# Hybrid encoder layer on eight cores: the tail's h1 transposed by a DMA, the gate product two turns behind

## Chip, cores and metric

One Trainium2 chip, all eight cores, one program. Time is device microseconds of the slowest core. Each core has TensorE (PE), VectorE (DVE), ScalarE (ACT), GpSimd (POOL), SyncE (SP, which only starts DMAs here) and 16 DMA engines.

## The reference, cut to what matters

```python
y_s = jax.nn.gelu(y_s)
y_s = y_s * jax.nn.sigmoid(y_s @ w_glu + b_glu)
y_s = y_s * jax.nn.silu(z_s)
mix = jnp.concatenate([y_s, y_n], axis=-1) @ w_out     # y_n: neighbourhood attention, gated
h = h + rms_norm(mix, norm_post)                       # this h is "h1" below
e = rms_norm(p @ w_ple, ple_norm)
h = h + jax.nn.sigmoid(h @ w_ple_gate) * e
```

Batch 4, sequence 8192, model width 1024. Each core has half a sequence, 4096 tokens. Products are in bf16 with float32 sums; x, h1 and the output are float32.

## The kernel before

Four blocks run one after the other: `block_u` (SSM input projection), `block_m` (scan, attention projections), `block_a` (attention) and `block_t`, the tail, which holds all that the reference lines above compute. Between blocks all engines meet. The change touches `block_t` alone.

The tail works through 32 turns t, each for 128 tokens, and GLU work runs five turns ahead (`LEAD = 5`): the loop starts at t = -5, and item n = t + 5 is one quarter (column tile ct = n % 4) of token group j = n // 4 of 512 tokens. Every engine has its program written out in order; engines meet only at semaphores, and an instruction that waits holds back all behind it on its engine. In turn t:

- TensorE: output product `("out", t)` (L1585, 16 matmuls, PSUM banks 0 and 1; for a new token group it needs four items of `mix`); the transposes `("trn", t-1)` of h1b (L1594, 8, bank 6); PLE product `("ple", t)` (L1604, 4, banks 2 and 3); GLU product `("glu", n)` (L1615, 4, bank 7); gate product `("gate", t-1)` (L1625, 16, banks 4 and 5).
- ScalarE: Square of the output product with its row sum (L1541); GELU of y, item n+4 (L1530); Tanh of z (L1547); Square of the PLE product (L1552); Tanh of the GLU product (L1557); h1b, the bf16 copy of h1 (L1562), which waits for h1; Tanh of the gate product (L1567).
- VectorE: `gate_e(t-2)`, et = (sg+1)*et (L1635); the copy of the transposed h1b from PSUM into h1T (L1646); h1 = out * rs1 * norm (L1656); h1 += x (L1661); et = ple * rs2 * norm (L1666); three products of the GLU item (L1675, L1678, L1683), of which the last is `mix`.
- GpSimd: rs1 from the sum of squares (L1514, then L1516), rs2 likewise, then `fin`, the addition et + h1 of turn t-2 (L1520).
- SyncE: loads of y and z for a token group every fourth turn, x for turn t+2 (`loadx`), the store of turn t-3.

GELU items end with turn 22 (n + 4 = 31) and GLU items with turn 26 (n = 31). `Banks.take` gives a key its PSUM bank and counts how often a bank has been emptied; `wait_empty` waits for that count. VectorE empties the banks of `out` and `ple` by an `engine_nop` behind a wait for its own product:

```python
e.wait_ge(s["h1"], 2 * t + 1)
B.emptied(k, q.engine_nop())
```

Of the kernel before, what the change touches and what calls it, by code (L numbers as in the profile page):

```python
# [6 lines left out]
F32 = mybir.dt.float32  # L7
# [1407 lines left out]
LEAD = 5  # L1415


def block_t(c, P, X):

    nc, dr, B = c.nc, c.dr, c.banks  # L1420
    with ExitStack() as st:
# [6 lines left out]
        h1 = [sbt(nc, st, "h1_%d" % i, [128, D], F32) for i in range(3)]  # L1428
        et = [sbt(nc, st, "et%d" % i, [128, D], F32) for i in range(4)]
# [8 lines left out]
        ident = sbt(nc, st, "ident", [128, 128], BF16)  # L1438
        d_id = c.loads("ident")
# [3 lines left out]
        d_out = [c.loads("out%d" % i) for i in range(4)]  # L1443
        names = ("set", "gelu", "tz", "yz", "mix", "sq1", "sq2", "rs1", "rs2", "h1", "h1b", "e", "sg", "et", "fin")
        s = {n: c.sem("t_" + n) for n in names}

        for t in range(-LEAD, 33):
            if 0 <= t < 32:
                B.take(("out", t), 0)
            if t >= 1:  # L1450
                B.take(("trn", t - 1), 6)
            if 0 <= t < 32:
                B.take(("ple", t), 2)
            if t < 32 - LEAD:
                B.take(("glu", t + LEAD), 7)
            if t >= 1:
                B.take(("gate", t - 1), 4)

        def sp_prog(q):
            e = c.sp.on(q)  # L1460
            loady(q, 0)
            d_id_start(q)
# [6 lines left out]
            for t in range(35):  # L1469
# [18 lines left out]
        def d_id_start(q):  # L1488
            d_id.start(q.dma_start(out=h1[0][:, 0:128], in_=dr["cst"][:, C_ID:C_ID + 128]))
# [12 lines left out]
        def pool_prog(q):  # L1502
# [3 lines left out]
            e.settle(q.tensor_scalar(out=bh[:], in0=X.bglu[:], scalar1=0.5, scalar2=None, op0=ALU.mult))  # L1506
            d_id.wait(e, 0)
            q.tensor_copy(out=ident[:], in_=h1[0][:, 0:128]).then_inc(s["set"], 1)
            for t in range(34):
# [7 lines left out]
                if t >= 2:  # L1517
                    u = t - 2
                    e.wait_ge(s["et"], u + 1)
                    q.tensor_tensor(out=et[u % 4][:], in0=et[u % 4][:], in1=h1[u % 3][:], op=ALU.add).then_inc(s["fin"], 1)  # L1520

        def act_prog(q):
# [12 lines left out]
            for t in range(-LEAD, 33):  # L1535
# [34 lines left out]
        def pe_prog(q):  # L1570
            e = c.pe.on(q)
            for t in range(-LEAD, 33):
                if 0 <= t < 32:
# [4 lines left out]
                    B.wait_empty(e, k)  # L1578
                    for h in range(2):
# [8 lines left out]
                if t >= 1:  # L1588
                    k = ("trn", t - 1)
                    e.wait_ge(s["set"], 1)  # L1590
                    e.wait_ge(s["h1b"], t)
                    B.wait_empty(e, k)
                    for kt in range(8):
                        ins = q.transpose(out=B.b16(k)[:, 128 * kt:128 * kt + 128],  # L1594
                                          in_=h1b[(t - 1) % 2][:, 128 * kt:128 * kt + 128], identity=ident[:])
                    B.filled(k, ins)
                if 0 <= t < 32:
# [3 lines left out]
                    B.wait_empty(e, k)  # L1601
                    for h in range(2):
# [257 lines left out]
```

## Time and profile before

| | |
|---|---|
| median of three runs | 1288.52 us (1285.23 to 1292.25) |
| profiled execution, its own time | 1293.81 us |
| its span (slowest core, core 2) | 1292.3 us |
| spans of the eight cores | 1270.1 to 1292.3 us |
| mean granted TensorE clock, core 2 | 0.910 of full speed |
| busy, share of the span: PE, DVE, ACT, POOL | 79%, 71%, 50%, 19% |
| tail | from about 941 us to the end of the span |

Shares of busy time are means over stages with different limits, so what the change is worth is to be read from the tail alone. Times in the rows are microseconds from the start of the span; a matmul group that the records hold incompletely has a smaller count (x15 for 16). In a row of the timeline the bracket holds the idle time of that engine before the instruction, and who ended it.

### The profile page before, as it was taken

The page shows a single profiled execution, that of the slowest core. Times are in us where ns is not written, and L with a number is a line of the kernel's source. Part 1 is how long each engine was busy: PE and PEld are TensorE (multiplying, and loading weights), DVE is VectorE, ACT ScalarE, POOL GpSimd, SP SyncE. Part 2 cuts the span into 40 slices and gives each one's busy share as a digit, 9 for nine tenths or more (in the row PEclk, how much of TensorE's full clock was granted, in tenths as well). Part 3 has the DMA queues.
Part 4 walks back from the last instruction along what each step waited for, and adds up shares of the span by engine and source line. Part 5 has one row for each costly group of instructions (what it writes and reads, how often), then busy time and mean ns, then how long its engine had stood idle before and what let it go on. Part 6 is the DMA issues. An engine that isn't in the chain of part 4 may idle for free. (4 is left out here: it accounts for less than half of the span.)

```text
span 1292.3 us, 21651 instructions; the slowest of 8 cores (1270.1 to 1292.3 us)
## 1 busy us (share of the span) xinstructions
PE 1022.0 (79%) x6639; PEld 511.0 (40%) x6736; DVE 922.4 (71%) x1359; ACT 640.0 (50%) x1007; POOL 242.5 (19%) x261
## 2 busy tenths in 40 slices
PE   2878998556589888898898826677749998999885
PEld 0323443223245454454454413344414444444442
DVE  0376989447577887787776416789947889888984
ACT  1443553103244544454445257799845655655442
POOL 2000000010000000000000003345512544545433
PEclk9889999787799999999999957789959999999998
DMA  9965997966424444345234295777153444442331
GB/s 170 177 108 104 192 193 164 189 139 139 106 82 107 117 153 107 93 114 164 84 104 126 92 312 119 158 211 213 34 128 111 127 139 151 131 147 99 98 115 65
DMA packets 87135, 173.92 MB, mean 135 GB/s; under 512 B 17776, under 2 KB 58864, under 8 KB 82672
## 3 DMA queue, kind: packets, MB, share of 16 engines
q1 hardware_dynamic: 80256, 128.10, 31.4%
q0 software_dynamic: 6768, 44.44, 21.0%
q8 instruction: 57, 0.93, 0.3%
q14 instruction: 54, 0.44, 0.1%
HBM read 153.76 MB, written 61.08 MB: 166 GB/s over the span
## 5 line engine op out<-in xcount | busy, mean ns | idle before, releaser
L1374 DVE TENSOR_TENSOR sb_E<-sb_E,sb_x 128x1024 bf16<-128x1024 bf16 (+3 forms) x128 | 118.5, 968 | 55.2 <-ACT sb_E L1296 54.7
L1625 PE MATMUL ps<-sb_wgate,sb_h1T 128*128 128x512 bf16 x500 | 116.4, 383 | 18.3 <-DVE sb_h1T L1646 16.5
L401 PE MATMUL ps<-sb_x,sb_wu 128*128 128x512 bf16 x468 | 110.3, 391 | 20.3 <-DVE sb_ust L436 19.3
L1296 ACT ACTIVATE sb_E<-ps 128x1024 bf16<-128x1024 f32 (+5 forms) x144 | 108.5, 810 | 21.3 <-PE ps L1319 20.7
L1319 PE MATMUL ps<-sb_Qb,sb_Kb 64*128 64x256 bf16 (+3 forms) x544 | 54.1, 276 | 67.0 <-ACT sb_E L1296 30.7
L1260 POOL TENSOR_TENSOR sb_mixn<-sb_nz,sb_rd 128x512 bf16<-128x512 f32 (+1 forms) x36 | 73.1, 2031 | 126.2 <-DVE sb_nz L1398 126.1
L1345 PE MATMUL ps<-sb_E,sb_Vb 128*64 128x256 bf16 (+4 forms) x1088 | 84.1, 276 | 7.6 <-DVE sb_E L1374 4.4
L1520 POOL TENSOR_TENSOR sb_et<-sb_et,sb_h 128x1024 f32<-128x1024 f32 x32 | 87.8, 2745 | 11.2 <-DVE sb_et L1635 11.2
L863 PE MATMUL ps<-sb_x,sb_wk 128*128 128x512 bf16 x279 | 73.2, 408 | 13.8 <-PEq L578 13.0
L1625 PEld LDWEIGHTS ps<-sb_wgate,sb_h1T 128*128 128x128 bf16 x512 | 48.4, 98 | 85.7 <-issue 33.3
L401 PEld LDWEIGHTS ps<-sb_x,sb_wu 128*128 128x128 bf16 x480 | 48.0, 100 | 80.8 <-issue 28.0
L1562 ACT ACTIVATE sb_h1b<-sb_h 128x1024 bf16<-128x1024 f32 x32 | 33.9, 1059 | 84.4 <-DVE sb_h L1661 84.4
L401 PE MATMUL ps<-sb_x,sb_wz 128*128 128x512 bf16 x252 | 61.5, 401 | 15.6 <-DVE sb_ust L436 15.4
L1585 PE MATMUL ps<-sb_wout,sb_mixn 128*128 128x512 bf16 x250 | 66.7, 387 | 2.5 <-DVEq L1659 2.2
L863 PE MATMUL ps<-sb_x,sb_wn 128*128 128x512 bf16 x241 | 67.7, 425 | 0.8
L358 ACT ACTIVATE sb_sq<-sb_x 128x2048 bf16<-128x2048 bf16 x32 | 59.2, 1899 | 17.4 <-DMA sb_x<-xs 17.4
L1585 PE MATMUL ps<-sb_wout,sb_x 128*128 128x512 bf16 x249 | 65.9, 384 | 0.5 <-ACT sb_h1b L1562 0.2
L1661 DVE TENSOR_TENSOR sb_h<-sb_h,sb_xo 128x1024 f32<-128x1024 f32 x32 | 61.3, 1914 | 6.9 <-DVE sb_h L1656 6.9
L861 PE MATMUL ps<-sb_wv,sb_x 128*128 128x512 bf16 x271 | 65.5, 379 | 0.8
L1345 PEld LDWEIGHTS ps<-sb_E,sb_Vb 128*64 128x64 bf16 x1088 | 50.2, 120 | 36.6 <-issue 34.6
L830 ACT ACTIVATE sb_Ts<-ps 128x384 bf16<-128x384 f32 x64 | 29.7, 490 | 70.5 <-PE ps L947 70.5
L1541 ACT ACTIVATE sb_junk<-ps 128x1024 bf16<-128x1024 f32 x32 | 32.8, 1024 | 52.5 <-PE ps L1585 52.2
(203 smaller groups left out, 2096.1 us busy)
## 6 DMA issues: line engine op xcount, KB each, us to landing
sb_xo<-xo SPq DMA_DIRECT2D x32, 512.0 KB, 4.0
out<-sb_et SPq DMA_DIRECT2D x32, 512.0 KB, 2.9
sb_x<-xs POOLq DMA_DIRECT2D x15, 1024.0 KB, 11.9
sb_x<-xn POOLq DMA_DIRECT2D x9, 1024.0 KB, 8.9
u_d<-sb_ust SPq DMA_DIRECT2D x128, 64.0 KB, 5.7
sb_Ub<-u_d SPq DMA_DIRECT2D x32, 256.0 KB, 4.9
v_d<-sb_Vs SPq DMA_DIRECT2D x9, 768.0 KB, 7.0
sb_Vb<-v_d SPq DMA_DIRECT2D x9, 768.0 KB, 7.9
```

The lines of the kernel that those rows point to most:

```text
L358: q.activation(out=sq[s % 2][:, 4 * h:4 * h + 4, :], in_=xb[s % NX][:, 4 * h:4 * h + 4, :], func=AF.Square).then_inc(s_sq, 1)
L401: ins = q.matmul(B.pair(k)[:, (ct % 2) * 512:(ct % 2) * 512 + 512], lhsT=w[:, kt, ct * 128:(ct + 1) * 128], rhs=x[:, kt, :], start=(kt == ...
L861: ins = q.matmul(B.f32(k), lhsT=x[:, kt, cs], rhs=wv[:, kt, :], start=(kt == 0), stop=(kt == 7))
L863: ins = q.matmul(B.f32(k), lhsT=W[nm][:, kt, cs], rhs=x[:, kt, :], start=(kt == 0), stop=(kt == 7))
L1260: q.tensor_tensor(out=X.mixn[:, hp, :].rearrange("p (j c r) -> p j c r", j=8, c=8)[:, :, :, r0:r0 + nr], in0=nz[m % 2][:, 0:64 * nr].rearr ...
L1296: B.emptied(k, q.activation(out=E[n % NE][:, 0:2 * m].rearrange("p (h m) -> p h m", h=2), in_=B.pair(k).rearrange("p (h m) -> p h m", h=2) ...
L1345: ins = q.matmul(ps[rows, o0:o0 + c7], lhsT=lhsT, rhs=E[n % NE][:, x0:x0 + c7], start=(n % 4 == 0 and kb == 0), stop=(n % 4 == 3 and kb == ...
L1374: q.tensor_tensor(out=ev, in0=ev, in1=tv, op=ALU.mult).then_inc(s_prob, 1)
L1520: q.tensor_tensor(out=et[u % 4][:], in0=et[u % 4][:], in1=h1[u % 3][:], op=ALU.add).then_inc(s["fin"], 1)
L1585: ins = q.matmul(B.pair(k)[:, 512 * h:512 * h + 512], lhsT=lhsT, rhs=X.wout[:, (kt + 4) % 8, 512 * h:512 * h + 512], start=(kt == 0), stop ...
L1625: ins = q.matmul(B.pair(k)[:, 512 * h:512 * h + 512], lhsT=h1T[(t - 1) % 2][:, kt, :], rhs=X.wgate[:, kt, 512 * h:512 * h + 512], start=(k ...
L1661: q.tensor_tensor(out=h1[t % 3][:], in0=h1[t % 3][:], in1=xo[t % 3][:], op=ALU.add).then_inc(s["h1"], 1)
```

## The change

- The eight transposes on TensorE, their PSUM bank, the identity and the copy on VectorE go. Instead SyncE starts one DMA transpose of h1b (128x1024 bf16) into h1T in each turn, once h1b of the turn before is there and the gate product that read this h1T buffer is done.
- The gate product comes two turns behind the output product instead of one, and all that follows it (Tanh, `gate_e`, `fin`, the store) one turn later. The loop gets one more turn, 34 instead of 33. There are five buffers of h1 instead of three and six of et instead of four.
- The banks of `out` and `ple` are no longer counted; TensorE waits for the semaphore of VectorE's products L1656 and L1666 of the turn before. The two nops and VectorE's waits for its own products ahead of them go (the one ahead of L1661 stays, since L1661 needs it).
- The GLU product alternates between banks 6 and 7.

```diff
+NH = 5
+NO = 6
 def block_t(c, P, X):
-        ident = sbt(nc, st, "ident", [128, 128], BF16)
+        d_trn = [c.loads("trn%d" % i) for i in range(2)]
-        for t in range(-LEAD, 33):
+        for t in range(-LEAD, 34):
             if 0 <= t < 32:
-                B.take(("out", t), 0)
-            if t >= 1:
-                B.take(("trn", t - 1), 6)
+                B.take(("out", t), 0, 0)
             if 0 <= t < 32:
-                B.take(("ple", t), 2)
+                B.take(("ple", t), 2, 0)
             if t < 32 - LEAD:
-                B.take(("glu", t + LEAD), 7)
-            if t >= 1:
-                B.take(("gate", t - 1), 4)
+                B.take(("glu", t + LEAD), 6 + (t + LEAD) % 2)
+            if t >= 2:
+                B.take(("gate", t - 2), 4)
         def sp_prog(q):
...
+                if 1 <= t < 33:
+                    u = t - 1
+                    e.wait_ge(s["h1b"], u + 1)
+                    if u >= 2:
+                        B.wait_full(e, ("gate", u - 2))
+                    d_trn[u % 2].start(q.dma_start_transpose(out=h1T[u % 2][:], in_=h1b[u % 2][:]))
...
-                if t >= 3:
-                    e.wait_ge(s["fin"], t - 2)
-                    d_out[(t - 3) % 4].start(q.dma_start(out=dr["out"][t - 3], in_=et[(t - 3) % 4][:]))
+                if t >= 4:
+                    e.wait_ge(s["fin"], t - 3)
+                    d_out[(t - 4) % NO].start(q.dma_start(out=dr["out"][t - 4], in_=et[(t - 4) % NO][:]))
         def pool_prog(q):
...
-                if t >= 2:
-                    u = t - 2
+                if t >= 3:
+                    u = t - 3
                     e.wait_ge(s["et"], u + 1)
-                    q.tensor_tensor(out=et[u % 4][:], in0=et[u % 4][:], in1=h1[u % 3][:], op=ALU.add).then_inc(s["fin"], 1)
+                    q.tensor_tensor(out=et[u % NO][:], in0=et[u % NO][:], in1=h1[u % NH][:], op=ALU.add).then_inc(s["fin"], 1)
         def act_prog(q):
...
                     e.wait_ge(s["h1"], 2 * t + 2)
                     if t >= 2:
-                        B.wait_full(e, ("trn", t - 2))
-                    q.activation(out=h1b[t % 2][:], in_=h1[t % 3][:], func=AF.Copy).then_inc(s["h1b"], 1)
-                if t >= 1:
-                    k = ("gate", t - 1)
+                        d_trn[t % 2].wait(e, t // 2 - 1)
+                    q.activation(out=h1b[t % 2][:], in_=h1[t % NH][:], func=AF.Copy).then_inc(s["h1b"], 1)
+                if t >= 2:
+                    k = ("gate", t - 2)
                     B.wait_full(e, k)
...
         def pe_prog(q):
...
                     B.wait_empty(e, k)
+                    if t >= 1:
+                        e.wait_ge(s["h1"], 2 * t - 1)
...
-                if t >= 1:
-                    k = ("trn", t - 1)
-                    e.wait_ge(s["set"], 1)
-                    e.wait_ge(s["h1b"], t)
-                    B.wait_empty(e, k)
-                    for kt in range(8):
-                        ins = q.transpose(out=B.b16(k)[:, 128 * kt:128 * kt + 128],
-                                          in_=h1b[(t - 1) % 2][:, 128 * kt:128 * kt + 128], identity=ident[:])
-                    B.filled(k, ins)
...
                     B.wait_empty(e, k)
+                    if t >= 1:
+                        e.wait_ge(s["e"], t)
...
-                if t >= 1:
-                    k = ("gate", t - 1)
+                if t >= 2:
+                    k = ("gate", t - 2)
                     X.d["wgate"].wait(e, 0)
-                    B.wait_read(e, ("trn", t - 1))
+                    d_trn[t % 2].wait(e, t // 2 - 1)
                     B.wait_empty(e, k)
...
         def dve_prog(q):
...
-            for t in range(-LEAD, 34):
-                if t >= 2:
-                    gate_e(t - 2)
-                if 1 <= t < 33:
-                    k = ("trn", t - 1)
-                    B.wait_full(e, k)
-                    if t >= 3:
-                        B.wait_full(e, ("gate", t - 3))
-                    B.emptied(k, q.tensor_copy(out=h1T[(t - 1) % 2][:].rearrange("p a b -> p (a b)"), in_=B.b16(k)))
+            for t in range(-LEAD, 35):
+                if t >= 3:
+                    gate_e(t - 3)
...
-                    if t >= 3:
-                        e.wait_ge(s["fin"], t - 2)
+                    if t >= NH:
+                        e.wait_ge(s["fin"], t - NH + 1)
...
                     e.wait_ge(s["h1"], 2 * t + 1)
-                    B.emptied(k, q.engine_nop())
                     d_xo[t % 3].wait(e, t // 3)
...
-                    e.wait_ge(s["e"], t + 1)
-                    B.emptied(k, q.engine_nop())
```

## Rows read from the trace of the kernel before

**Rows 1.** Windows of the tail: busy time of each engine, granted clock, DMA share, GB/s.

```profile
1098.00:1192.00 94.00, 91.53 (x470) 42.91 (x480) 82.13 (x81) 56.76 (x90) 46.35 (x50) 1.00 0.37 129
...
1192.00:1242.00 50.00, 44.73 (x231) 20.68 (x234) 43.63 (x38) 24.66 (x39) 21.49 (x25) 1.00 0.34 103
```

**Rows 2.** Timeline, VectorE: L1656 of turns 0, 22, 27 and 31 (start, duration).

```profile
973.42 1.28 DVE L1656 SCALAR_TENSOR_TENSOR sb_h<-ps,sb_rr,sb_npost 128x1024 f32<-128x1024 f32 x1 [5.31 <-POOL sb_rr L1516]
...
1183.33 1.28 DVE L1656 SCALAR_TENSOR_TENSOR sb_h<-ps,sb_rr,sb_npost 128x1024 f32<-128x1024 f32 x1 [0.33 <-POOL sb_rr L1516]
...
1233.44 1.28 DVE L1656 SCALAR_TENSOR_TENSOR sb_h<-ps,sb_rr,sb_npost 128x1024 f32<-128x1024 f32 x1 [0.33 <-POOL sb_rr L1516]
...
1270.24 1.28 DVE L1656 SCALAR_TENSOR_TENSOR sb_h<-ps,sb_rr,sb_npost 128x1024 f32<-128x1024 f32 x1 [0.32 <-POOL sb_rr L1516]
```

**Rows 3.** Timeline, turns 7 and 8; in brackets idle time and its releaser.

```profile
1038.50 1.28 DVE L1656 SCALAR_TENSOR_TENSOR sb_h<-ps,sb_rr,sb_npost 128x1024 f32<-128x1024 f32 x1 [0.40 <-POOL sb_rr L1516]
...
1039.98 1.23 DVE L1661 TENSOR_TENSOR sb_h<-sb_h,sb_xo 128x1024 f32<-128x1024 f32 x1 [0.20 <-DVE sb_h L1656]
1040.33 3.10 POOL L1520 TENSOR_TENSOR sb_et<-sb_et,sb_h 128x1024 f32<-128x1024 f32 x1
...
1045.57 1.02 ACT L1541 ACTIVATE sb_junk<-ps 128x1024 bf16<-128x1024 f32 x1 [2.24 <-PE ps L1585]
1045.63 1.22 DVE L1635 SCALAR_TENSOR_TENSOR sb_et<-sb_sg,sb_et 128x1024 f32<-128x1024 bf16 x1
...
1046.84 0.19 POOL L1514 TENSOR_SCALAR sb_rr<-sb_ss 128x1 f32<-128x1 f32 x1 [3.41 <-ACT sb_junk L1541]
...
1047.91 1.28 DVE L1656 SCALAR_TENSOR_TENSOR sb_h<-ps,sb_rr,sb_npost 128x1024 f32<-128x1024 f32 x1 [0.46 <-POOL sb_rr L1516]
```

**Rows 4.** Timeline, turn 9, the first long one.

```profile
1054.92 1.02 ACT L1541 ACTIVATE sb_junk<-ps 128x1024 bf16<-128x1024 f32 x1 [2.18 <-PE ps L1585]
...
1056.20 0.56 POOL L1514 TENSOR_SCALAR sb_rr<-sb_ss 128x1 f32<-128x1 f32 x1 [2.84 <-ACT sb_junk L1541]
...
1057.64 1.28 DVE L1656 SCALAR_TENSOR_TENSOR sb_h<-ps,sb_rr,sb_npost 128x1024 f32<-128x1024 f32 x1 [0.33 <-POOL sb_rr L1516]
...
1059.10 2.34 POOL L1520 TENSOR_TENSOR sb_et<-sb_et,sb_h 128x1024 f32<-128x1024 f32 x1
1059.13 3.39 DVE L1661 TENSOR_TENSOR sb_h<-sb_h,sb_xo 128x1024 f32<-128x1024 f32 x1 [0.20 <-DVE sb_h L1656]
```

**Rows 5.** Timeline, turn 24: VectorE's L1635 and a GpSimd instruction.

```profile
1201.31 1.22 DVE L1635 SCALAR_TENSOR_TENSOR sb_et<-sb_sg,sb_et 128x1024 f32<-128x1024 bf16 x1
1201.59 1.34 POOL L1516 TENSOR_TENSOR sb_rr<-sb_rr,sb_nhalf 128x1 f32<-128x1 f32 x1
```

**Rows 6.** Timeline, turn 30, from one L1541 to the next.

```profile
1258.99 1.02 ACT L1541 ACTIVATE sb_junk<-ps 128x1024 bf16<-128x1024 f32 x1 [0.78 <-PE ps L1585]
...
1262.43 2.35 POOL L1520 TENSOR_TENSOR sb_et<-sb_et,sb_h 128x1024 f32<-128x1024 f32 x1
1262.81 3.05 DVE L1661 TENSOR_TENSOR sb_h<-sb_h,sb_xo 128x1024 f32<-128x1024 f32 x1 [0.20 <-DVE sb_h L1656]
...
1267.88 1.02 ACT L1541 ACTIVATE sb_junk<-ps 128x1024 bf16<-128x1024 f32 x1
```

**Rows 7.** Timeline, TensorE: the last gate product.

```profile
1279.18 5.13 PE L1625 MATMUL ps<-sb_wgate,sb_h1T 128*128 128x512 bf16 x15 [2.33 <-DVE sb_h1T L1646]
```

**Rows 8.** Timeline, VectorE: the fourth GLU product, ahead of turn 0.

```profile
964.58 0.69 DVE L1683 SCALAR_TENSOR_TENSOR sb_x<-sb_th,sb_x 128x512 bf16<-128x512 bf16 x1 [0.32 <-ACT sb_th L1557]
```

**Rows 9.** Chain that ended last (start, us, what): a fast turn's output product; a transpose.

```profile
1041.96 3.45 PE ps L1585 x16
...
1096.00 0.46 PE ps L1594 x8
```

**Rows 10.** DMA: a queue's packets over the whole span; loads of y (KB, us to landing).

```profile
q1 hardware_dynamic: 80256, 128.10, 31.4%
...
sb_x<-y_d SPq DMA_DIRECT2D x61, 64.0 KB, 2.6
```

More of the change, by code:

```diff
@@ L1427, in block_t @@
         xo = [sbt(nc, st, "xo%d" % i, [128, D], F32) for i in range(3)]
-        h1 = [sbt(nc, st, "h1_%d" % i, [128, D], F32) for i in range(3)]
-        et = [sbt(nc, st, "et%d" % i, [128, D], F32) for i in range(4)]
+        h1 = [sbt(nc, st, "h1_%d" % i, [128, D], F32) for i in range(NH)]
+        et = [sbt(nc, st, "et%d" % i, [128, D], F32) for i in range(NO)]
         h1b = [sbt(nc, st, "h1b%d" % i, [128, D], BF16) for i in range(2)]
@@ L1442, in block_t @@
         d_xo = [c.loads("xo%d" % i) for i in range(3)]
-        d_out = [c.loads("out%d" % i) for i in range(4)]
+        d_out = [c.loads("out%d" % i) for i in range(NO)]
         names = ("set", "gelu", "tz", "yz", "mix", "sq1", "sq2", "rs1", "rs2", "h1", "h1b", "e", "sg", "et", "fin")
         s = {n: c.sem("t_" + n) for n in names}
-        for t in range(-LEAD, 33):
+        for t in range(-LEAD, 34):
             if 0 <= t < 32:
-                B.take(("out", t), 0)
-            if t >= 1:
-                B.take(("trn", t - 1), 6)
+                B.take(("out", t), 0, 0)
             if 0 <= t < 32:
-                B.take(("ple", t), 2)
+                B.take(("ple", t), 2, 0)
             if t < 32 - LEAD:
-                B.take(("glu", t + LEAD), 7)
-            if t >= 1:
-                B.take(("gate", t - 1), 4)
+                B.take(("glu", t + LEAD), 6 + (t + LEAD) % 2)
+            if t >= 2:
+                B.take(("gate", t - 2), 4)
         def sp_prog(q):
@@ L1468, in sp_prog @@
             loady(q, 2)
-            for t in range(35):
+            for t in range(36):
+                if 1 <= t < 33:
[4 more added lines that the diff above has]
+                    d_trn[u % 2].start(q.dma_start_transpose(out=h1T[u % 2][:], in_=h1b[u % 2][:]))
                 if t % 4 == 0 and t < 32:
@@ L1505, in pool_prog @@
             X.d["bglu"].wait(e, 0)
[L1506 to L1509, printed above, removed]
+            q.tensor_scalar(out=bh[:], in0=X.bglu[:], scalar1=0.5, scalar2=None, op0=ALU.mult).then_inc(s["set"], 1)
+            for t in range(35):
                 if t < 32:
@@ L1534, in act_prog @@
             e.wait_ge(s["set"], 1)
-            for t in range(-LEAD, 33):
+            for t in range(-LEAD, 34):
                 n = t + LEAD
@@ L1571, in pe_prog @@
             e = c.pe.on(q)
-            for t in range(-LEAD, 33):
+            for t in range(-LEAD, 34):
                 if 0 <= t < 32:
@@ L1624, in pe_prog @@
                         for kt in range(8):
-                            ins = q.matmul(B.pair(k)[:, 512 * h:512 * h + 512], lhsT=h1T[(t - 1) % 2][:, kt, :],
+                            ins = q.matmul(B.pair(k)[:, 512 * h:512 * h + 512], lhsT=h1T[t % 2][:, kt, :],
                                            rhs=X.wgate[:, kt, 512 * h:512 * h + 512], start=(kt == 0), stop=(kt == 7))
```

20 lines of the change are left out of this document (8 added, 12 removed).

## The prediction, written before the change was run

> **What bounds the kernel now.** Only the tail changes, so I read the windows of the tail first, then the timeline of single turns, then the chain. The tail is 32 turns, one per block of 128 tokens. From turn 0's L1656 to turn 31's it takes 1270.24 - 973.42 = 296.8 us [rows 2]: 9.54 a turn up to turn 22, 10.02 a turn from 22 to 27, and 9.20 a turn at the end. TensorE is busy 91.5 of 94 us in the fast stretch, but 44.7 of 50 us in the one behind it, where VectorE has 43.6 [rows 1]. So there are two kinds of turn, and the reader is to see what separates them.
>
> I measure each turn from the start of L1541, the Square of the output product. In a short turn TensorE sets the pace: from 1045.57 to 1054.92 is 9.35 us [rows 3, 4]. VectorE starts L1656 at 1038.50 and finishes the L1635 of the next turn at 1046.85, 8.35 later; then it copies h1T and still idles 0.46 until GpSimd's rs1 comes [rows 3]. L1514 begins 1.27 after L1541, L1656 2.34 after it. The addition L1661 starts 1.49 after L1656 [rows 4].
>
> In a long turn two additions collide. GpSimd's L1520 starts 4.18 after L1541 (1059.10), 0.03 us ahead of L1661, which then lasts 3.39 and ends 3.42 after L1520 began [rows 4]. Where L1661 is first, it is L1520 that stretches, to 3.10 [rows 3]. So a turn is short only if L1656 starts no later than 4.18 - 1.49 = 2.69 after L1541; the short turn has 0.35 us in hand. A smaller clash of the same kind: L1635 delays GpSimd's rs1, L1514 taking 0.56 instead of 0.19 [rows 3, 4] and L1516 1.34 [rows 5].
>
> The Trainium skill (SBUF — State Buffer, Who interferes with whom) says that a VectorE instruction with two SBUF inputs and a GpSimd one that reads SBUF exclude each other, and the later one fully blocks. By that rule alone L1661 would end 2.34 + 1.23, about 3.57, after L1520 began [rows 3, 4], the long turn worked out below would be 0.15 longer and the forecast 1287; the row shows 3.42, and the sum below goes by the row.
>
> **The change, part by part.** (1) TensorE loses eight transposes, 0.46 us a turn [rows 9]. Its own turn becomes 9.35 - 0.46 = 8.89. (2) VectorE loses the copy h1T, which sits between L1635 and L1656. In the short turn this is cover, not path: L1656 waits for rs1 behind it [rows 3]. VectorE can't get below its other loop: L1656 to the end of L1635 takes 8.35, and where L1635 lies over L1514 the rs1 comes 0.56 plus a further 0.88 behind L1514's start, 0.93 after L1635 ends [rows 4]. That makes 9.28 for a turn of VectorE and GpSimd together, with the copy or without. Before, TensorE's 9.35 was slower than 9.28 and the phase held. With 8.89, L1656 slips by 0.39 against L1541 in each turn, and 0.35 is all there is. So I expect the collision to begin by about turn 4 or 5 and to come in every turn.
>
> What a colliding turn then costs: L1541 to L1520 4.18 [rows 4], L1520 to the end of L1661 3.42 [rows 4, 6], and from there through ScalarE's h1b and the gate's Tanh to the next L1541 1267.88 - 1265.86 = 2.02 [rows 6]. Sum 9.62. TensorE (8.89) is not on this loop, and nor is the new gate product, whose result is a turn older. It is locked: L1661 ends 2.02 before the next L1541, VectorE's four products put L1635 over L1516 again, as in [rows 5], and L1656 comes more than 3 us after L1541, past the 2.69. In the last turns the loop has no GLU work: 8.89 was reached once (1258.99 to 1267.88 [rows 6]); I take 8.8. In turns 23 to 26 no GELU stands before the second Square, but GpSimd is late by itself when L1516 has waited; between 8.8 and 9.62, I take 9.4, nearer to the turns with GLU work.
>
> (3) TensorE waits on the products h1 and e instead of a nop behind them. In colliding turns it has 9.62 - 8.89 = 0.7 us of slack, in short ones VectorE is early; nothing. What this moves on VectorE only brings it sooner to a wait for GpSimd. (4) GLU in two banks: in the main turns both the Tanh and the bank are early, nothing. In the five GLU turns ahead of turn 0, TensorE no longer waits for each Tanh; but the first output product also needs VectorE's fourth mixed product, and that one waited only 0.32 us for the Tanh before it [rows 8]. Three of these are 1.0 us; bounds 0 and 4. (5) h1, et, out with more buffers, fin waits later: no wait on them shows now; nothing. The identity's load and cast go; they are done before turn 0.
>
> (6) The DMA transpose, one per turn on SP's queue, 256 KB. SP waits for h1b and for gate(u-2), both early; behind it are the loads of y, zs and xo and the store, all needed a turn later. No row shows a transpose. Below: a 64 KB load lands in 2.6 us [rows 10]. Above: 81 ns a packet (31.4% of 16 x 1292.3 us over 80256 packets [rows 10]), 1024 pieces of 256 bytes over 16 engines 5.2 us, and with the landing 7.8. If it moved two bytes at a time, 131072 packets would be 663 us a turn; I treat that as the far bound and not as likely. I take 7.8. h1b ends about 1.0 before the next L1541 (the 2.02 less a Tanh of the size of L1541, 1.02 [rows 6]); then come a turn, 9.6, and the PLE and GLU products, eight matmuls at 3.45/16 = 0.22 [rows 9], 1.7. So the gate product two turns behind is 12.3 us away and hides it. Without that cover, at one turn behind, 2.7 us would be left and 5 a turn would show.
>
> (7) The end: one more turn. gate(30) waits for Tanh(29), which in ScalarE's order stands behind h1b(31), some 6.5 us after L1656(31) (L1541 to the end of L1661 6.87, less the 2.34 to L1656, plus 2.0 [rows 3, 6]). TensorE has then been idle over 4 us and runs the product as slowly as the last one now, 5.13 us [rows 7]; then a Tanh and its hand-overs, 1.3; gate(31) starts 13.0 after L1656(31), where before it was 1279.18 - 1270.24 = 8.9 [rows 2, 7], and takes 3.5 instead of 5.1. Plus 2.5; bounds 0 and 4.1.
>
> **The sum.** Turns 0 to 5: 5 x 8.9 = 44.5. Turns 5 to 23: 18 x 9.62 = 173.2. Turns 23 to 27: 4 x 9.4 = 37.6. Turns 27 to 31: 4 x 8.8 = 35.2. Together 290.5, against 296.8: 6.3 less. GLU start 1.0 less, end 2.5 more: 4.8 us gained. The profiled execution took 1293.81 (span 1292.3), so it would be 1289.0; it lies 5.3 above the median of the three runs, 1288.52, and from the median the forecast is 1283.7, rounded 1284.
>
> **Rivals.** A: TensorE sets the pace. If the phase recovers (a slow turn followed by short ones) the mean nears the 9.28 of VectorE and GpSimd: 18 x 0.34 = 6 less, 1278. If L1661 stays ahead throughout, 18 x 0.73 = 13 less, 1271. For it: four long turns were followed by ten short ones now. Against: a 9.35 turn of TensorE stood behind that recovery.
>
> B, the other side: the transpose is the bound. Its place is the loop h1b, transpose, gate(u), output product three turns on: h1b 1.2, D, two products of 3.5, then 0.2 and from L1541 to the end of L1661 4.18 + 3.42: 16 + D for three turns. It decides from D = 13 us on; each microsecond beyond costs a third of one in some 27 turns, 9 us in all, so D = 14 gives 1293 and D = 16 gives 1311. Or by the engines: other transfers take 0.35 of 9.6 us [rows 1], which leaves 6.2; in pieces of 128 bytes the transpose would hold the engines 10.4, a turn 13.8, and 31 turns 130 us more, 1414. For it: nothing in the trace measures the crossing of partitions. Against: 5.2 us fits. The Trainium skill (VectorE: DVE Perf Modes, The three transpose paths) gives 1309 ns for a 128x128 block by DMA; eight in a row are an estimated 10.5 us, which as latency hides and as engine time gives this rival.
>
> C: the collision costs what it costs now, 10.0 a turn [rows 2], since it was TensorE after all that made it long: 18 x 0.4 = 7 more, 1291.
>
> **How the numbers follow.** A measurement of this kernel tells about 0.5% (6.4 us) from no change. Forecast 0.52 (own range 1278 to 1289, since 0 to 4 us in the start and the end and 0.2 in a turn are open), A 0.20, B 0.20, C 0.08. Faster (below 1282.1): A and a third of the forecast, 0.36. Slower (above 1295): B all but 0.01, C 0.02, some of the forecast's tail 0.02: 0.23. Same: 0.41. The range leaves out the large half of B and a little of A: 1270 to 1298.
>
> **What would show it.** L1661 of 2.5 to 3.4 us in nearly all turns from the fifth on, and L1541 spaced 9.6; L1656 over 3 us after it; TensorE idle before L1585 for L1656; L1635 ending just before L1516 does. The transposes landing under 12 us. Five GLU turns without waits for Tanh. gate(31) 13 us after the last L1656. I am wrong if L1661 stays at 1.23 us (A), or if gate products wait for the DMA (B).

## The result, and the profile after

Median 1284.11 us (1278.97 to 1344.07, 20 runs) against 1291.99 us (1285.23 to 1386.05, 20 runs) for the kernel before; ratio 0.9947, 95% interval 0.9928 to 0.9966, so 4.4 to 9.3 us less. Disturbed runs, which make up the upper ends, are left out of the ratio. The forecast was 4.8 us less, inside that interval and at its lower end. That the median comes within 0.2 us of the forecast of 1284 us is luck: the forecast starts from 1288.52 us, the median of three runs, and twenty runs of the kernel before give 1291.99 us.

Lines have moved. The ones that count: Square of the output product L1540 (was L1541), rs1 and rs2 L1513 and L1515 (L1514, L1516), h1 L1644 (L1656), its addition L1648 (L1661), et L1653 (L1666), the gate's product on VectorE L1629 (L1635), fin L1519 (L1520), output product L1586 (L1585), PLE product L1598 (L1604), GLU product L1609 (L1615), gate product L1619 (L1625), h1b L1561, the gate's Tanh L1566.

The profiled execution has a span of 1279.4 us on core 4. Before the tail nothing was changed, and there the cores of either kernel differ among themselves by 20 us, so I compare from SyncE's first load of y to the end of the span, in the mean over the eight cores:

| us | before | after | forecast |
|---|---|---|---|
| first load of y to h1 of turn 0 | 30.35 | 29.36 | 1.0 less |
| turns 0 to 5 | 46.35 | 43.77 | 44.5 |
| turns 5 to 23 (18) | 173.01 | 172.98 | 173.2 |
| turns 23 to 27 (4) | 40.61 | 37.48 | 37.6 |
| turns 27 to 31 (4) | 36.78 | 34.16 | 35.2 |
| h1 of turn 31 to the end | 22.15 | 25.12 | 2.5 more |
| together | 349.26 | 342.87 | 4.8 less |

The tail became 6.4 us shorter, 1.6 us more than forecast. That turns 5 to 23 take the same time in both kernels is a coincidence of two mixtures: before, fourteen turns took 9.42 us in the mean and four 10.3, and after, all eighteen take about 9.61.

The stretches between turn 5 and turn 31 differ between the cores by about a tenth of a microsecond at most (turns 5 to 23: 172.91 to 173.04). The first stretch and the last do not repeat so well: in the changed kernel they lie between 28.4 and 30.0 and between 24.7 and 25.6 us. The starts of L1644 in turns 0, 4, 5, 27 and 31, from the timeline of core 4, answer to [rows 2]:

```profile
965.08 1.28 DVE L1644 SCALAR_TENSOR_TENSOR sb_h<-ps,sb_rr,sb_npost 128x1024 f32<-128x1024 f32 x1 [5.67 <-POOL sb_rr L1515]
...
999.51 1.28 DVE L1644 SCALAR_TENSOR_TENSOR sb_h<-ps,sb_rr,sb_npost 128x1024 f32<-128x1024 f32 x1 [0.86 <-POOL sb_rr L1515]
...
1009.47 1.28 DVE L1644 SCALAR_TENSOR_TENSOR sb_h<-ps,sb_rr,sb_npost 128x1024 f32<-128x1024 f32 x1 [0.59 <-POOL sb_rr L1515]
```
```profile
1219.99 1.28 DVE L1644 SCALAR_TENSOR_TENSOR sb_h<-ps,sb_rr,sb_npost 128x1024 f32<-128x1024 f32 x1 [0.59 <-POOL sb_rr L1515]
...
1254.15 1.28 DVE L1644 SCALAR_TENSOR_TENSOR sb_h<-ps,sb_rr,sb_npost 128x1024 f32<-128x1024 f32 x1 [0.92 <-POOL sb_rr L1515]
```

The windows answer to [rows 1] (busy time, granted clock, share of the DMA engines, GB/s):

```profile
975.00:1000.00 25.00, 25.00 (x110) 10.95 (x109) 18.50 (x20) 15.77 (x26) 7.21 (x11) 0.94 0.37 89
1000.00:1174.00 174.00, 161.50 (x728) 68.50 (x726) 154.19 (x127) 101.10 (x163) 84.73 (x93) 1.00 0.63 164
1174.00:1210.00 36.00, 34.13 (x155) 14.39 (x154) 32.12 (x28) 19.89 (x32) 17.50 (x18) 1.00 0.54 137
```

TensorE is busy all of 975 to 1000, the last short turns, and 161.5 of 174 us after that. Its granted clock is full, 1.00, in the long stretch: what it lost there it waited.

Turn 4 on the timeline, the first long one; it answers to [rows 4]:

```profile
996.69 1.02 ACT L1540 ACTIVATE sb_junk<-ps 128x1024 bf16<-128x1024 f32 x1 [1.28 <-PE ps L1586]
...
997.44 1.22 DVE L1629 SCALAR_TENSOR_TENSOR sb_et<-sb_sg,sb_et 128x1024 f32<-128x1024 bf16 x1
...
997.97 0.74 POOL L1513 TENSOR_SCALAR sb_rr<-sb_ss 128x1 f32<-128x1 f32 x1 [2.73 <-ACT sb_junk L1540]
...
999.51 1.28 DVE L1644 SCALAR_TENSOR_TENSOR sb_h<-ps,sb_rr,sb_npost 128x1024 f32<-128x1024 f32 x1 [0.86 <-POOL sb_rr L1515]
...
1000.86 2.35 POOL L1519 TENSOR_TENSOR sb_et<-sb_et,sb_h 128x1024 f32<-128x1024 f32 x1
1000.97 3.32 DVE L1648 TENSOR_TENSOR sb_h<-sb_h,sb_xo 128x1024 f32<-128x1024 f32 x1 [0.17 <-DVE sb_h L1644]
```

And turn 6, one of the steady ones, which answers to [rows 5]:

```profile
1015.91 1.02 ACT L1540 ACTIVATE sb_junk<-ps 128x1024 bf16<-128x1024 f32 x1
...
1017.28 1.22 DVE L1629 SCALAR_TENSOR_TENSOR sb_et<-sb_sg,sb_et 128x1024 f32<-128x1024 bf16 x1
...
1017.56 1.34 POOL L1515 TENSOR_TENSOR sb_rr<-sb_rr,sb_nhalf 128x1 f32<-128x1 f32 x1
...
1019.09 1.28 DVE L1644 SCALAR_TENSOR_TENSOR sb_h<-ps,sb_rr,sb_npost 128x1024 f32<-128x1024 f32 x1 [0.59 <-POOL sb_rr L1515]
...
1020.08 2.35 POOL L1519 TENSOR_TENSOR sb_et<-sb_et,sb_h 128x1024 f32<-128x1024 f32 x1
...
1020.54 2.96 DVE L1648 TENSOR_TENSOR sb_h<-sb_h,sb_xo 128x1024 f32<-128x1024 f32 x1 [0.17 <-DVE sb_h L1644]
...
1025.52 1.02 ACT L1540 ACTIVATE sb_junk<-ps 128x1024 bf16<-128x1024 f32 x1
```

In turn 4 the gate's product L1629 lies over rs1, and L1513 takes 0.74 us. L1644 starts 2.82 after the Square, past the 2.69, and fin is 0.11 us ahead of the addition, which then lasts 3.32. In turn 6 L1515 takes 1.34, L1644 starts 3.18 after the Square, fin 4.17 after it, and the addition ends at 1023.50, 3.42 after fin began. The next Square comes 9.61 after this one.

Who waited, from 1000 to 1190 (us in total, times, longest):

```profile
POOL sb_rr L1513 <- ACT sb_junk L1540: 87.3, 20, 4.4
ACT sb_h1b L1561 <- DVE sb_h L1648: 80.5, 20, 4.2
...
PE ps L1598 <- DVE sb_et L1653: 13.2, 20, 0.7
DVE sb_h L1644 <- POOL sb_rr L1515: 12.0, 20, 0.9
```

TensorE's wait stands before the PLE product, for L1653, and not before the output product. It is slack: the Square behind it waits for ScalarE's own h1b and Tanh.

DMA of the tail: queue, and issues with median time to landing; it answers to [rows 10]:

```profile
q1 hardware_dynamic: 48800, 49.95, 54.9%
...
sb_x<-y_d SPq DMA_DIRECT2D x55, 64.0 KB, 4.0
sb_h1T<-sb_h1b SPq DMA_TRANSPOSE x32, 3.2
```

A transpose lands 3.2 us after its issue, and on core 4 each gate product starts 4.6 us or more after its transpose has landed. The queue has 33,279 packets more than the 15,521 of the same part before, 1,040 per transpose, which is what pieces of 256 bytes give. The end, with the two gate products behind turn 31; it answers to [rows 7]:

```profile
1259.46 1.00 ACT L1566 ACTIVATE sb_sg<-ps 128x1024 bf16<-128x1024 f32 x1
...
1260.61 5.72 PE L1619 MATMUL ps<-sb_wgate,sb_h1T 128*128 128x512 bf16 x16 [4.96 <-ACT sb_sg L1566]
...
1267.65 3.61 PE L1619 MATMUL ps<-sb_wgate,sb_h1T 128*128 128x512 bf16 x16 [1.32 <-ACT sb_sg L1566]
```

### The profile page after: what moved, and what is told of

Same layout as the page of the kernel before. It is cut to its first block and busy times, and to the rows that moved or that the text cites. A ratio compares the mean times of both kernels' runs of the same rounds, so it can differ in the third digit from the quotient of the medians.

```text
span 1279.4 us, 21132 instructions; the slowest of 8 cores (1258.9 to 1279.4 us)
## 1 busy us (share of the span) xinstructions
PE 1017.3 (80%) x6480; PEld 494.9 (39%) x6480; DVE 912.8 (71%) x1327; ACT 636.3 (50%) x1007; POOL 244.0 (19%) x260
## 5 line engine op out<-in xcount | busy, mean ns | idle before, releaser
L1619 PE MATMUL ps<-sb_wgate,sb_h1T 128*128 128x512 bf16 x512 | 117.8, 384 | 6.3 <-ACT sb_sg L1566 6.3
L1561 ACT ACTIVATE sb_h1b<-sb_h 128x1024 bf16<-128x1024 f32 x32 | 33.8, 1057 | 122.9 <-DVE sb_h L1648 122.9
L1648 DVE TENSOR_TENSOR sb_h<-sb_h,sb_xo 128x1024 f32<-128x1024 f32 x32 | 84.8, 2650 | 5.9 <-DVE sb_h L1644 5.9
L1519 POOL TENSOR_TENSOR sb_et<-sb_et,sb_h 128x1024 f32<-128x1024 f32 x32 | 75.8, 2369 | 12.0 <-DVE sb_et L1629 12.0
L1619 PEld LDWEIGHTS ps<-sb_wgate,sb_h1T 128*128 128x128 bf16 x512 | 50.1, 99 | 69.4 <-issue 11.8
L1586 PE MATMUL ps<-sb_wout,sb_mixn 128*128 128x512 bf16 x256 | 67.4, 386 | 9.4 <-DVE sb_h L1644 5.7
L1586 PE MATMUL ps<-sb_wout,sb_x 128*128 128x512 bf16 x256 | 67.5, 387 | 0.0
L1644 DVE SCALAR_TENSOR_TENSOR sb_h<-ps,sb_rr,sb_npost 128x1024 f32<-128x1024 f32 x32 | 41.1, 1284 | 29.4 <-POOL sb_rr L1515 29.4
```

The costliest lines, as they stand in the source:

```text
L1519: q.tensor_tensor(out=et[u % NO][:], in0=et[u % NO][:], in1=h1[u % NH][:], op=ALU.add).then_inc(s["fin"], 1)
L1586: ins = q.matmul(B.pair(k)[:, 512 * h:512 * h + 512], lhsT=lhsT, rhs=X.wout[:, (kt + 4) % 8, 512 * h:512 * h + 512], start=(kt == 0), stop ...
L1644: q.scalar_tensor_tensor(out=h1[t % NH][:], in0=B.pair(k), scalar=rr[:, 0, t:t + 1], in1=X.npost[:], op0=ALU.mult, op1=ALU.mult).then_inc( ...
L1648: q.tensor_tensor(out=h1[t % NH][:], in0=h1[t % NH][:], in1=xo[t % 3][:], op=ALU.add).then_inc(s["h1"], 1)
```

## The experiments

The theory is that the tail's turn is set by the collision of fin with the addition h1 += x, and that TensorE, the transposes and the second GLU bank are off that path. Where a run was timed, its ratio is to the kernel before. The others are read from one profile each; since 18 turns agree between the cores to about a tenth of a microsecond (*one part alone*, below, is the exception), that settles hundredths of a turn. "Turns" are means over turns 5 to 23.

**fin after h1.** On the changed kernel, in `pool_prog`:

```diff
                     e.wait_ge(s["et"], u + 1)
+                    if t < 32:
+                        e.wait_ge(s["h1"], 2 * t + 2)
                     q.tensor_tensor(out=et[u % NO][:], in0=et[u % NO][:], in1=h1[u % NH][:], op=ALU.add)
```

> The changed kernel, in which GpSimd's addition fin also waits for h1 of the same turn, so that it cannot start ahead of VectorE's addition h1 += x. Theory (the pace is the collision of the two additions): h1 += x takes 1.23 us in every turn instead of some 2.97, and the loop through ScalarE falls to about 8.1 us, below TensorE's own turn of 8.63 us; turns of 8.65 to 8.8 us from turn 5 to 27 instead of 9.61 and 9.37, about 7.8 to 8.0 instead of 8.54 at the end; 20 us less than the changed kernel, some 1264 us. If it is GpSimd's rs1 behind the gate's product on VectorE (et = (sg+1)*et) that binds as well, turns of 9.28 and 6 us less. Rival (TensorE, or the DMA transposes, set the 9.61): turns stay at 9.6, no change.

Measured: 1258.58 us, ratio 0.972 (0.9681 to 0.9759). Turns 8.65 us, all 32 additions 1.22 to 1.23, turns 27 to 31 in 30.87 us. TensorE is busy 139.2 of 140 us:

```profile
1000.00:1140.00 140.00, 139.22 (x634) 62.66 (x645) 128.25 (x113) 91.64 (x145) 72.25 (x80) 1.00 0.68 181
```

A wait that is added to GpSimd and that holds fin back by up to 2.3 us in turns 5 to 23 takes 25 us off the tail (342.87 to 317.57), 5 more than expected. The turns lie at the lower end of the 8.65 to 8.8, turns 27 to 31 at 7.72 each lie below the 7.8 to 8.0, and the end, for which nothing was expected, is 1.8 us shorter. The 9.28 is no floor: not every turn pays for the clash with rs1 (from one L1644 to the next it is mostly twice about 8.45 us and once 9.13).

**The gate's Tanh ahead of h1b.** On the changed kernel, in `act_prog`, the block of the Tanh moves up, ahead of the wait for h1:

```diff
+                if t >= 2:
+                    k = ("gate", t - 2)
+                    B.wait_full(e, k)
+                    e.wait_ge(s["et"], t - 3)
+                    ins = q.activation(out=sg[t % 2][:], in_=B.pair(k), func=AF.Tanh, scale=0.5)
+                    B.emptied(k, ins)
                 if 0 <= t < 32:
                     e.wait_ge(s["h1"], 2 * t + 2)
...
-                if t >= 2:
-                    k = ("gate", t - 2)
-                    B.wait_full(e, k)
-                    e.wait_ge(s["et"], t - 3)
-                    ins = q.activation(out=sg[t % 2][:], in_=B.pair(k), func=AF.Tanh, scale=0.5)
-                    B.emptied(k, ins)
```

> The changed kernel, in which ScalarE takes the gate's Tanh ahead of h1b in each turn (the gate product is two turns behind and done by then, while ScalarE idles 4 us waiting for h1). Theory (a loop of 4.2 us from the Square to fin, 3.4 to the end of h1 += x, 2.0 through h1b and Tanh): the Tanh's 1.0 us leaves the loop, 9.61 falls to about 8.7, with h1 += x still long (2.3 to 3 us); about 15 to 18 us less than the changed kernel. The end is about 1 us shorter too. Rival (the long addition alone matters, ScalarE's order does not, or VectorE is full): turns stay at 9.4 to 9.6, under 4 us less.

Measured: 1269.01 us, ratio 0.9782 (0.9736 to 0.9827). Turns 8.98, the additions still 2.6 to 3.3 us, the end 21.39 us instead of 25.12. So the other arm of the loop, the one through ScalarE, was on it too; 0.63 of the Tanh's 1.0 us came back, where 0.9 was expected. Fin still comes first (timeline of core 0, L1519 0.65 us ahead of L1648, which stretches to 2.78):

```profile
1101.56 2.35 POOL L1519 TENSOR_TENSOR sb_et<-sb_et,sb_h 128x1024 f32<-128x1024 f32 x1
1102.21 2.78 DVE L1648 TENSOR_TENSOR sb_h<-sb_h,sb_xo 128x1024 f32<-128x1024 f32 x1 [0.17 <-DVE sb_h L1644]
...
1105.14 1.06 ACT L1567 ACTIVATE sb_h1b<-sb_h 128x1024 bf16<-128x1024 f32 x1 [1.04 <-DVE sb_h L1648]
...
1106.53 1.02 ACT L1540 ACTIVATE sb_junk<-ps 128x1024 bf16<-128x1024 f32 x1 [0.34 <-PE ps L1586]
```

The Square here starts 0.34 after ScalarE is free, when the output product ends. So it is in every second turn (8 of 16, 2.7 us in all, from 1023 to 1166 us on core 6). TensorE is late there because its PLE product waited for VectorE's L1653 (8 times, 2.9 us in all), which follows the long addition. That this wait is the missing 0.3 us a turn is my reading, and no run tests it.

**Both.**

> The changed kernel with both edits: fin waits for h1, Tanh ahead of h1b. Theory: both take the same loop below TensorE's own turn, so the second adds nothing to the first in the main turns: 8.65 to 8.8 us a turn, and a microsecond or two in the last turns and the end; about 1262 us. Rival (the two costs add up): 2 us a turn less than the changed kernel, 7.6, which TensorE's 8.63 excludes.

Measured: 1258.50 us, ratio 0.9708 (0.9668 to 0.9749). Turns 8.65, as with fin alone; the end is 19.87 us instead of 23.34. The two are not additive in the turns, as expected: with fin after h1 TensorE is the bound already. This version has the shortest tail, 28.7 us shorter than that of the changed kernel (342.87 to 314.16). By total time it can't be told from fin alone.

**The kernel before with fin after h1.** The same two lines in the kernel before.

> The kernel before with fin waiting for h1 of the same turn. Theory: its short turns were TensorE's 9.35 and stay; its long ones (turns 9 to 12 and 23 to 31) come down to 9.35 to 9.45; turns 5 to 23 take 169 us instead of 173, 23 to 27 37.6 instead of 40.6, the end 2 less: 9 us less than before, some 1282 us. So the pair without collisions shows what the rest of the change is worth, about 18 us, of which the collisions hid two thirds. Rival (long turns in the kernel before were due to TensorE waiting for the copy h1T): no change.

Measured: 1286.18 us, ratio 0.9928 (0.9895 to 0.9962). All additions 1.23 us, but turns of 9.55 and not 9.35 to 9.45; 5.7 us off the tail and not 9. What holds the turn is a loop through the copy that the change took away. In the timeline of core 4 the copy ends at 1104.44 behind the gate's product L1637, and TensorE's gate product waits for it:

```profile
1102.62 1.22 DVE L1637 SCALAR_TENSOR_TENSOR sb_et<-sb_sg,sb_et 128x1024 f32<-128x1024 bf16 x1
...
1103.76 0.68 DVE L1648 COPY sb_h1T<-ps 128x1024 bf16<-128x1024 bf16 x1
...
1104.70 3.61 PE L1627 MATMUL ps<-sb_wgate,sb_h1T 128*128 128x512 bf16 x15 [0.26 <-DVE sb_h1T L1648]
...
1107.63 2.37 POOL L1522 TENSOR_TENSOR sb_et<-sb_et,sb_h 128x1024 f32<-128x1024 f32 x1 [1.01 <-DVE sb_h L1663]
```

With fin held back, VectorE's product L1677 takes 1.64 us (its counterpart 1.36 in a short turn of the kernel before), the way from the start of h1 to the end of the gate's product is 8.57 instead of 8.35, and the copy and TensorE's gate product come late.

The same loop sets the short turns of the kernel before. On the timeline of its core 2, from one h1 over the copy to the h1 two turns on:

```profile
1117.50 1.28 DVE L1656 SCALAR_TENSOR_TENSOR sb_h<-ps,sb_rr,sb_npost 128x1024 f32<-128x1024 f32 x1 [0.33 <-POOL sb_rr L1516]
...
1125.78 0.69 DVE L1646 COPY sb_h1T<-ps 128x1024 bf16<-128x1024 bf16 x1
...
1126.71 3.61 PE L1625 MATMUL ps<-sb_wgate,sb_h1T 128*128 128x512 bf16 x15
...
1136.28 1.28 DVE L1656 SCALAR_TENSOR_TENSOR sb_h<-ps,sb_rr,sb_npost 128x1024 f32<-128x1024 f32 x1 [0.40 <-POOL sb_rr L1516]
```

The gate product starts 0.25 us after the copy ends, and so it does, to 0.01 us, from the third gate product on, on all eight cores, in short turns and long ones (apart from two products on each of two cores, whose first matmul is missing from the records). Behind it come the output product, the Square and rs1, and h1 again after 18.78 us, two turns of 9.39. So the copy is on the path of the short turns of the kernel before, and their 9.35 us is not TensorE's work alone.

Without collisions the pair stands at 343.60 to 317.57: the change is then worth 26 us, where 18 was expected. Collisions cost 5.7 us in the kernel before and 25.3 in the changed one, and so hide 20 of the 26.

**Four more matmuls on TensorE.** On the changed kernel, ahead of the PLE product (its bank is overwritten by the product itself):

```diff
+                    for _ in range(4):
+                        q.matmul(B.pair(k)[:, 0:512], lhsT=X.pT[:, 0, 128 * t:128 * t + 128],
+                                 rhs=X.wple[:, 0, 0:512], start=True, stop=True)
```

> The changed kernel with four more matmuls of 128x512 in each PLE product (computed and overwritten, 0.86 us of TensorE a turn). Theory: TensorE's turn becomes 8.63 + 0.86 = 9.49, above the 9.28 that VectorE and GpSimd need together, so L1644 stays near the Square and the collision does not begin before turn 23: h1 += x 1.23 us in turns 4 to 22, turns of 9.5 us, turns 5 to 23 in 171 us against 173 of the changed kernel. More work, and not slower. Rival (TensorE or the transposes set the 9.61): 0.86 more in a turn, 10.47, 15 us more from turn 5 to 23.

Measured: turns 9.50 us, turns 5 to 23 in 170.9 us against 173.0, h1 += x 1.22 to 1.23 us up to turn 29. So 0.86 us more work on TensorE makes the turn 0.11 shorter. It is not a gain to keep (the whole tail takes 343.3 us against 342.87, since the turns behind and the end get longer); it shows that the order of the two additions decides. In the timeline of core 5 the gate's product starts 0.11 ahead of the Square and is over before L1513; L1651 is ahead of fin by 0.36 us, and it is fin that stretches:

```profile
1105.62 1.22 DVE L1632 SCALAR_TENSOR_TENSOR sb_et<-sb_sg,sb_et 128x1024 f32<-128x1024 bf16 x1
1105.73 1.02 ACT L1540 ACTIVATE sb_junk<-ps 128x1024 bf16<-128x1024 f32 x1 [2.35 <-PE ps L1586]
...
1107.01 0.19 POOL L1513 TENSOR_SCALAR sb_rr<-sb_ss 128x1 f32<-128x1 f32 x1 [3.53 <-ACT sb_junk L1540]
...
1108.08 1.28 DVE L1647 SCALAR_TENSOR_TENSOR sb_h<-ps,sb_rr,sb_npost 128x1024 f32<-128x1024 f32 x1 [1.25 <-POOL sb_rr L1515]
...
1109.54 1.23 DVE L1651 TENSOR_TENSOR sb_h<-sb_h,sb_xo 128x1024 f32<-128x1024 f32 x1 [0.17 <-DVE sb_h L1647]
1109.90 3.08 POOL L1519 TENSOR_TENSOR sb_et<-sb_et,sb_h 128x1024 f32<-128x1024 f32 x1
```

One step was missed: after turn 22, too, the collision stayed away up to turn 29, and additions of 3.21 and 3.10 us come in turns 30 and 31 alone. There it is a near tie: on core 5, in the turn whose Square is at 1181.71, fin starts 0.06 us behind the addition. Why the tie falls on this side was not followed.

**Two more matmuls.** The same with `range(2)`.

> The changed kernel with two more matmuls of 128x512 in each PLE product (0.43 us of TensorE a turn). Theory: 9.06 is still below 9.28, L1644 slips by 0.2 a turn, the collision begins a few turns later than now (turn 6 or 7 instead of 4) and then lasts; turns of 9.61 as in the changed kernel, 172 to 173 us from turn 5 to 23: work on TensorE that costs nothing. Rival (TensorE paces): 10.04 a turn.

Measured: turns 9.58. The first long addition (3.41 us) is that of turn 7; from then on 2.5 to 3.0 us and turns of 9.61. The 0.43 us cost nothing. The slip was smaller than expected: on core 2, h1 starts 2.28, 2.40, 2.51, 2.64 and 2.76 us after the Square in turns 3 to 7, 0.12 a turn and not 0.2. TensorE's turn there is 9.06, so VectorE and GpSimd together need 9.18 and not 9.28.

**The two matmuls where nothing collides.** fin after h1, and two more matmuls.

> The changed kernel with fin waiting for h1 (8.65 us a turn, measured) and the two more matmuls in each PLE product. Theory: without collisions TensorE is the bound at 8.63, so the 0.43 us now shows in full: 9.08 a turn, 163.5 us from turn 5 to 23 instead of 155.8. Where the same two matmuls lie under collisions they cost nothing. Rival (8.65 is a limit of VectorE or ScalarE): 8.65 to 8.8.

Measured: turns 9.07, turns 5 to 23 in 163.3 us against 155.75. The same work costs 0.42 us a turn here and nothing in the run above: in the changed kernel TensorE is the bound without collisions, and not with them.

**Two transposes in each turn.** On the changed kernel, h1X a second pair of tiles:

```diff
                     d_trn[u % 2].start(q.dma_start_transpose(out=h1T[u % 2][:], in_=h1b[u % 2][:]))
+                    d_trn[u % 2].start(q.dma_start_transpose(out=h1X[u % 2][:], in_=h1b[u % 2][:]))
...
-        d_trn[t % 2].wait(e, t // 2 - 1)
+        d_trn[t % 2].wait(e, 2 * (t // 2 - 1) + 1)
```

> The changed kernel with a second DMA transpose of h1b in each turn into a tile that nothing reads, and waits for both (five buffers of et instead of six). Theory (the transpose is hidden: 3.2 us to landing against some 12 us): both land in 5 to 7 us and the tail's turns stay at 9.61 to 0.02 us; the end stays within 0.5 us. Rival (the DMA is near its limit): gate products wait for it and turns get longer by a microsecond or more.

Measured: turns 9.61, the end 25.33 against 25.12, and each of the two lands 3.3 us after its issue, less than the 5 to 7 expected:

```profile
sb_h1T<-sb_h1b SPq DMA_TRANSPOSE x32, 3.3
sb_h1X<-sb_h1b SPq DMA_TRANSPOSE x32, 3.3
```

The transpose is hidden with room for another. Turns 23 to 27 took 37.13 us against 37.48; five buffers of et or a shifted phase may be why, and this was not followed.

**GLU product in one bank.** On the changed kernel:

```diff
-                B.take(("glu", t + LEAD), 6 + (t + LEAD) % 2)
+                B.take(("glu", t + LEAD), 7)
```

> The changed kernel with the GLU product in one PSUM bank, as before the change. Theory: only the five GLU turns ahead of turn 0 feel it, 1.0 to 1.2 us from the first GLU product to the first h1; from turn 0 on nothing changes by more than 0.1 us a turn. Rival (the second bank is part of what changed the turns): turns move by some tenths.

Measured: to h1 of turn 0 30.29 us against 29.36, 0.9 more; turns 9.61 as before, turns 23 to 31 equal to 0.01 us. This stretch varies from run to run: with two banks the eight runs lie between 29.02 and 29.62, with one bank the four lie between 30.29 and 30.56. The second bank is worth about a microsecond, once.

**One part alone.** The kernel before, where TensorE waits for the products and the nops are gone:

```diff
-                    B.emptied(k, q.engine_nop())
...
+                    if t >= 1:
+                        e.wait_ge(s["h1"], 2 * t - 1)
```

> The kernel before with one part of the change alone: TensorE waits for the products h1 and e, the two nops go. Theory: it frees no engine that binds, so short turns stay at 9.4; but VectorE's addition starts 0.03 us sooner, and it was by 0.03 us that it lost to fin in turn 9, so the four long turns 9 to 12 may vanish or move: 173.0 us from turn 5 to 23, or 169 to 170 if they vanish. Rival (the nop and its hand-over lie on the path of each turn): 0.1 to 0.3 us less in every turn, the first ones too.

Measured: on three cores (2, 5, 7) turns 9 to 12 are as long as before, the additions 2.8 to 3.4 us, and turns 5 to 23 take 172.3 us; on the other five turns 9 to 12 are short, the additions 1.23 us, and the same stretch takes 169.2 or 170.1. In the kernel before, it was long on all eight, 173.0. So turn 9 is a tie that hundredths decide: in the kernel before, fin leads by up to 0.05 us on all eight cores; with this part it leads by up to 0.02 on the three cores with long turns and is up to 0.02 behind on the other five. The mean is 2.3 us less (170.71), and turns 23 to 27 take 1.0 us less (39.61). A fixed gain in each turn, the rival, is small: turns 0 to 5 take 46.15 us against 46.35 on the seven cores where TensorE's clock was the same, 0.04 a turn.

## Where the prediction held and where it did not, step by step

- Two kinds of turn, told apart by whether fin or h1 += x starts first: shown, by *fin after h1* and *four more matmuls*.
- The locked turn of 9.62: measured 9.61 on every core. Its terms: Square to fin 4.17 (4.18 taken), fin to the end of the addition 3.42 (3.42), to the next Square 2.02 (2.02). That both arms are on it is shown by taking the collision away (8.65) or the Tanh (8.98).
- The copy as cover and not as path: wrong. It is cover for L1656, but TensorE's gate product waits for it in every short turn (see *the kernel before with fin after h1*). I read the 9.35 as TensorE's own work; it is a loop through the copy.
- So TensorE's own turn of 8.89 was too long: measured 8.63 (turn 2 to 3, and the steady turns of *fin after h1*). I took the 0.46 of the transposes off the 9.35 and priced the copy's part, the other 0.26, at nothing. The 9.28 of VectorE and GpSimd was too long as well: 9.18, from turn 3 to 4 and in *two more matmuls*. The slip is then 0.55 a turn and not 0.39; it brings L1644 from 2.27 to 2.82 after the Square in one turn, past the limit in turn 4.
- A slower slip would have changed little: *two more matmuls* moves the onset to turn 7 and takes 2.5 us off the tail (340.39 for 342.87). Of these, 1.05 us come from TensorE's clock, which all eight cores kept there in turns 1 and 2 and three of eight in the changed kernel, 0.35 from the other turns up to turn 5, 0.45 from turns 5 to 23, and the rest from the start and the end.
- Turns 0 to 5: 43.8 for 44.5, near only because misses cancel. The two turns from 0 to 2 have no gate product; TensorE waits 2.1 us for h1 in each, and where it kept its clock they took 7.47, where not 9.16. Then come 8.63 and 9.19, and the last, from turn 4 to 5, already holds the first collision: 9.96. I had counted 8.9 each.
- Waits on the products themselves as nothing: right for the changed kernel, where TensorE has slack; alone it is worth 2.3 us in turns 5 to 23, by the tie, and 3.0 in the whole tail (349.26 to 346.30). TensorE's new wait was forecast before the output product and stands before the PLE product, at no cost.
- GLU in two banks, 1.0: measured 0.9 to 1.0, in a stretch that varies by 0.6 between runs.
- The transpose: 7.8 us taken, 3.2 measured; the 256-byte pieces were right, their price was not. 81 ns a packet would make 5.2 us of engine time. The window's DMA share rose from 0.37 [rows 1] to 0.63, 0.26 of a turn of 9.6, 2.5 us for the 65 packets of each engine, about 40 ns a packet. The mean over all packets of a queue, most of them larger, was too dear by a factor of two. None of this reached the time, since the transpose is hidden either way. The Trainium skill (VectorE: DVE Perf Modes, The three transpose paths) has 1309 ns for one block of 128x128; eight blocks land here in 3.2 us, 0.4 us each, so the 10.5 us estimated from that figure is three times too long for this DMA, and the measurement decides.
- The end: 2.97 more, 2.5 forecast. gate(30) behind an idle of 4.96 us took 5.72 at a granted clock of 0.50, not the 5.13 of its predecessor.
- Turns 23 to 27, 9.4 each: measured 9.37. The 9.4 was taken between two bounds and not worked out, so that it fits is luck. On core 4 fin starts 3.82 to 3.89 us after the Square there, 0.3 sooner than in the turns ahead, and from h1 to h1 it is 9.27 to 9.34 us in three turns and 9.62 in the last.
- Turns 27 to 31, 8.8 each: measured 8.54. The 8.89 that I leaned on held a wait for the PLE product behind the transposes: the second Square started 1.31 us after the first, and starts 1.00 after it now.
- The rival "TensorE sets the pace" fails by the long additions. With one more wait on GpSimd it would have been right in kind, at 8.65 us a turn. The rival "the transpose is the bound" falls by *two transposes*; that with the old price of a collision, 10.0, by the 9.61.

The Trainium skill (SBUF — State Buffer, Who interferes with whom) calls the port pair that VectorE and GpSimd share an exclusive lock, and has the later of two such instructions wait. With full blocking, as I read it, the addition would take its 1.23 us after fin ends. In turn 6 fin ends at 1022.43 and the addition 1.07 later, so the rule names the right pair and the right order, and this reading of it is 0.16 us too dear a turn, 3 us over turns 5 to 23. The measurement decides.

## What to carry to other kernels

When work comes off the loop that sets the pace, look at who is held in phase by that pace: here the 9.35 us of the short turns had kept two additions on VectorE and GpSimd in the good order, with 0.35 us in hand. An engine that is busy 97% of the time need not be the bound: look at what the instruction behind each of its short gaps waits for; here it was a copy on VectorE. Where two instructions stretch each other as these additions do, write the order that the critical one needs into a wait, even if it makes the other wait for 2 us. And an instruction that a deeper pipeline has made early (the gate's Tanh) has to be moved ahead of the wait that it no longer needs to stand behind.

## What was not expected of the hardware

The same idle of 2.1 us on TensorE leaves its clock at full speed in one turn and not in the next. Core 4, granted clock (the number ahead of the DMA share) in the output products of turns 1 and 2, then in gate(30) and gate(31):

```profile
966.50:970.00 3.50, 3.50 (x17) 1.61 (x18) 3.29 (x4) 1.08 (x2) 0.49 (x1) 1.00 0.01 2
974.00:979.00 5.00, 5.00 (x16) 1.96 (x17) 4.40 (x5) 1.06 (x2) 0.47 (x1) 0.66 0.28 52
1260.60:1264.60 4.00, 3.99 (x10) 1.48 (x11) 1.20 (x1) 0.00 (x0) 2.34 (x1) 0.50 0.68 197
1267.60:1271.20 3.60, 3.55 (x16) 1.50 (x16) 1.22 (x1) 0.00 (x0) 2.21 (x1) 1.00 0.00 0
```

1.00 behind an idle of 2.09 us, 0.66 behind one of 2.13 us, and on core 0 both times 1.00; on cores 1 and 2 it is the other way round, so the 0.04 us between the two idles is not the reason. What decides is not known. (0.66 is a mean: matmuls inside that product start 0.43 us apart, and 0.22 at its beginning and end.) This makes 1.7 us between cores of the same program, in a stretch that else repeats to a tenth. A DMA transpose of 128x1024 bf16 from SBUF to SBUF holds SyncE's queue for 1.24 us and lands in 3.2, and a second one right behind it lands as fast.
